# One decay pair moved by a tile, two roots for one, and value products in one block, in a hybrid decoder step

## The diff under test

Three edits. The second decay unit moves in the unit list from behind gate tile 5 to behind gate tile 4, and ScalarE's four exponentials of that pair from behind gate tile 7 to behind gate tile 6. In the latent attention, one inverse root per tile over the 16 sums of queries and keys becomes two of 8 columns, each released by its own sums, and VectorE waits for the first before it scales the queries and for the second before it scales the keys. In the paged stage the value products of a batch, until now half at page 25 and half at page 29 of the next batch, all stand at page 25.

```diff
-            + [(GA, 0), (GA, 1), ("f", 0), (GA, 2), (GA, 3), (GA, 4), (GA, 5), ("f", 1), (GA, 6), (GA, 7), (GA, 8)]\
+            + [(GA, 0), (GA, 1), ("f", 0), (GA, 2), (GA, 3), (GA, 4), ("f", 1), (GA, 5), (GA, 6), (GA, 7), (GA, 8)]\
...
-                        if (b, i) in ((GA, 3), (GA, 7)):
+                        if (b, i) in ((GA, 3), (GA, 6)):
                             exps(0 if i == 3 else 1)
...
             def _(pool):
                 for t in range(TILES):
-                    pool.wait_ge(h_summed, t + 1)
-                    c.inverse_root(pool, rqk[0:rows(t), t % 2].rearrange("p a h -> p (a h)")).then_inc(h_rooted, 1)
+                    for a in range(2):
+                        pool.wait_ge(h_summed, 2 * t + a + 1)
+                        c.inverse_root(pool, rqk[0:rows(t), t % 2, a, :]).then_inc(h_rooted, 1)
...
-                        act.wait_ge(h_summed, t)
+                        act.wait_ge(h_summed, 2 * t)
...
                     step(dve, dve.tensor_reduce(rq, sqq[0:r, :, :], X, ALU.add))
-                    step(dve, dve.tensor_scalar(rq, rq, EPS, None, ALU.add))
+                    dve.tensor_scalar(rq, rq, EPS, None, ALU.add).then_inc(h_summed, 1)
...
-                    dve.wait_ge(h_rooted, t + 1)
+                    dve.wait_ge(h_rooted, 2 * t + 1)
                     step(dve, dve.tensor_tensor(qt, qt, over(rq, 2, QKD), ALU.mult))
...
+                    dve.wait_ge(h_rooted, 2 * t + 2)
                     if t < PT:
                         dve.tensor_tensor(kt[:, :, 0:NOPE], kt[:, :, 0:NOPE], over(rk, 2, NOPE), ALU.mult)
...
-          "maximum": 16, "spread": 18, "shift": (19, 20, 21, 22), "exp": (20, 21, 22, 23), "values": (25, 29),
+          "maximum": 16, "spread": 18, "shift": (19, 20, 21, 22), "exp": (20, 21, 22, 23), "values": (25,),
           "keep": 30, "fold": 33, "add": 34}
     LAST = 35
     RUN = U // len(AT["values"])
```

## The computation

```
z = rmsnorm(x, ln) @ w_in
q_a, k_a, v_a, g_a, f_a, c_q, c_kv, k_r, g_b = split(z)
# gated linear attention: decays
logf = log_sigmoid(f_a @ w_f2 + b_f) / 16          # 256 columns, made as two groups of 128
cum = cumsum(logf) in each chunk of 64 tokens
...                                                # q and k are scaled by exp of cum, less its middle or end
# latent attention: per-head norms
q = rmsnorm((rmsnorm(c_q) @ w_uq), qh_norm)        # 8 heads of 64 + 32
k = rmsnorm(concat(ckv_n @ w_uk, k_r), kh_norm)
# rotation of the last 32 columns, causal softmax attention over the prompt
# samples: for each of the 32 pages of a sample
s = q . k(page);  m_new = max(m, s);  acc = acc * exp(m - m_new) + exp(s - m_new) . v(page)
```

## Baseline

| | before |
|---|---|
| median of three runs | 1843.11 us |
| the profiled execution | 1840.05 us, span 1837.9 us |
| TensorE busy | 1692.6 us (92% of the span) |
| VectorE busy | 1001.8 us (55%) |
| ScalarE busy | 762.8 us (42%) |
| GpSimd busy | 381.8 us (21%) |
| granted TensorE clock, mean | 0.963 |
| TensorE's longest waits: transposes of the latent queries, for VectorE | 16.5 us in 9 waits, longest 8.5 us |
| TensorE's wait for weights in the projection | 5.7 us, one wait |

### Profiler output for the unedited kernel

One profiled execution on the slowest core, in us unless ns is written; L12 is line 12 of the kernel. 1 busy time (PEld: TensorE's weight loads), 2 busy tenths in 40 slices (PEclk: granted clock), 3 DMA queues, 4 the chain that ended last, 5 costly groups with the idle time before them and its releaser, 6 DMA issues. The chain is left out here.

```text
span 1837.9 us, 30896 instructions
## 1 busy us (share of the span) xinstructions
PE 1692.6 (92%) x10659; PEld 1449.3 (79%) x10659; DVE 1001.8 (55%) x1895; ACT 762.8 (42%) x1621; POOL 381.8 (21%) x592
## 2 busy tenths in 40 slices
PE   6999898779799979999999999995897999999998
PEld 5898698545366649999899899994786888989686
DVE  3311610756566655768667677584534655556711
ACT  5313621424445425545455454451323454554400
POOL 1000000423212233323223223220201032233300
PEclk9999998889899979999999999998898999999999
DMA  5112122220200023212223223220522001012421
GB/s 203 45 52 71 64 66 99 79 86 12 75 1 1 1 75 82 75 34 72 72 59 79 63 56 88 54 56 0 189 92 65 26 26 51 26 51 83 130 69 57
DMA packets 127645, 118.95 MB, mean 65 GB/s; under 512 B 47490, under 2 KB 109779, under 8 KB 127123
## 3 DMA queue, kind: packets, MB, share of 16 engines
q1 hardware_dynamic: 122802, 109.61, 20.6%
q10 hardware_dynamic: 4704, 7.59, 1.2%
HBM read 98.23 MB, written 18.91 MB: 64 GB/s over the span
## 5 line engine op out<-in xcount | busy, mean ns | idle before, releaser
L1657 PE MATMUL pg_k<-keys_queries,latents_high 128*128 128x288 f32 x2048 | 376.2, 306 | 0.0
L1657 PEld LDWEIGHTS pg_k<-keys_queries,latents_high 128*128 128x128 f32 x2048 | 296.2, 189 | 0.4 <-issue 0.4
L2251 PE MATMUL rg_z<-x_odd_high,rg_w_parts 128*128 128x364 f32 (+1 forms) x960 | 242.2, 332 | 6.2 <-DVE x_odd_low L213 6.2
L1724 ACT ACTIVATE sq_p<-pg_k 128x512 f32<-128x512 f32 x256 | 153.0, 598 | 224.6 <-PE pg_k L1657 224.6
L1774 DVE TENSOR_REDUCE ss<-sq_p 128x8 f32<-128x512 f32 x256 | 174.9, 683 | 122.5 <-ACT sq_p L1724 121.3
L1657 PE MATMUL pg_k<-keys_queries,latents_low 128*128 128x288 f32 x1024 | 220.0, 296 | 0.0
L2251 PEld LDWEIGHTS rg_z<-x_odd_high,rg_w_parts 128*128 128x128 f32 x960 | 172.0, 190 | 8.4 <-issue 7.9
L1657 PEld LDWEIGHTS pg_k<-keys_queries,latents_low 128*128 128x128 f32 x1024 | 163.7, 188 | 0.0
L2251 PE MATMUL rg_z<-x_odd_low,rg_w_parts 128*128 128x364 f32 (+1 forms) x480 | 158.5, 330 | 0.0
L1769 DVE TENSOR_TENSOR latents_low<-pg_c,latents_high 128x256 fp32r<-128x256 f32 x256 | 107.5, 420 | 49.9 <-ACT latents_high L1717 45.9
L473 PE MATMUL pz<-w_even_high,x_even_high 128*128 128x512 f32 (+2 forms) x288 | 107.2, 373 | 9.0 <-DVE w_even_low L213 5.7
(11 more groups left out here) (396 smaller groups left out, 3233.9 us busy)
## 6 DMA issues: line engine op xcount, KB each, us to landing
cp<-in_cache_ckv SPq DMA_DIRECT2D x256, 128.0 KB, 2.0
w_even<-in_w_in_even SPq DMA_DIRECT2D x24, 256.0 KB, 2.9
wu<-in_w_in_odd SPq DMA_DIRECT2D x10, 512.0 KB, 4.1
wg<-in_w_in_odd SPq DMA_DIRECT2D x10, 512.0 KB, 5.1
kr<-in_cache_kr SPq DMA_DIRECT2D x256, 16.0 KB, 1.8
out_w<-in_w_out_even SPq DMA_DIRECT2D x8, 512.0 KB, 4.7
out_res<-in_x_p SPq DMA_DIRECT2D x8, 512.0 KB, 4.2
mid_x_mid<-out_y SPq DMA_DIRECT2D x8, 512.0 KB, 2.9
```

The costliest lines, as they stand in the source:

```text
L1657: mm = pe.matmul(pk[p % 2][:, a, 0:WIDE + HQ // 2], w[:, p % CS, k, :], WQ[:, b % 2, k, s, a, :], start=(m == 0 and k == 0), stop=(m == 2 ...
L1724: act.activation(sq[:, p % 2, :, :].rearrange("p (a h) w -> p a (h w)", a=2), pk[p % 2][:, :, 0:WIDE], ACT.Square, scale=QKD ** -0.5).then ...
L2251: mm = pe.matmul(pz[z][:, j, 0:m], w[:, k, :], x[:, k, t0:t0 + m], start=(k == 0 and part == 0), stop=(k == KC - 1 and part == 2))
```

## Timing with the edit

The kernel now needs 0.87% less time.

The kernel with the change takes 1828.95 us, the median of ten runs (1821.58 to 1835.64); the kernel before, in ten runs beside it, 1845.26 us (1841.39 to 1849.33). The ratio is 0.9913, with a 95% interval of 0.9900 to 0.9926: about 16 us faster, at least 13.6 us.

A forecast was written before the change was run, and what follows sets the result against it. The prediction took waits between engines to set the end of each edited stage, with TensorE setting the pace in the pages. Its terms of -4, -3.5 and about -0.5 us summed to -8 us: 1835.0 us, range 1829 to 1841 us.

The forecast's parts named there:

- all three terms: Predicted savings by stage: input projection -4 us, latent attention -3.5 us, paged batches about -0.5 us.
- the input projection: Stage where TensorE waits 5.70 and 2.48 us on VectorE around the key and value tiles; claimed -4 us.
- 3.5 us for the second decay pair: Input projection: VectorE's 3.53 us of idling for its product goes, and the chain behind comes 3.5 us earlier.
- the new wait behind the moved product: Input projection: the next gate tile must wait for an eviction, about 1 us, only eating into TensorE's 5.70 us wait.
- the clock, for which 0.5 us was given: Input projection: a matmul takes 0.61 us at a low clock; a shorter wait may give back some 0.5 us.
- The second part: Latent attention: roots of half the columns, estimated at 1.8 us, run under VectorE's work; claimed -3.5 us.
- The last tile: Latent attention: TensorE waits 8.55 us for VectorE in the final tile; claimed a saving of about 2.6 us.
- the other eight tiles: Latent attention: TensorE nearly bound by its own matmuls and ScalarE's evictions there; claimed 0.1 us saved each.
- The third part: Paged batches: number of value products unchanged, TensorE sets the pace, one break less per batch; about -0.5 us in all.
- A break: Paged batches: the interruption between two blocks of value products; one less per batch, about -0.5 us over all batches.
- The strongest rival: Paged batches: evicting engines run dry, seven batches lose about 2 us each, giving 1849 us; slower overall was given 0.04.

## Review

### Why the prediction was right in direction and small in size

1835.0 us was forecast, 8 us less than before, with a range of 1829 to 1841 us; 1828.95 us was measured, 0.05 us below the range's lower edge, and the kernel is 16 us faster than the kernel before in runs beside it (1845.26 us), not 8. No step pointed the wrong way; the sizes of all three terms were too small.

**The main cause of the gain** is the input projection: VectorE's second decay pair starts without a wait, and with it all that hangs on it comes earlier. From the first decay product to the gated attention it is 6.1 us shorter (134.9 to 128.8 us); the forecast was 4 us. Its 3.5 us for the second decay pair came true (VectorE's start moved 4.36 us, 0.9 of it an earlier first product), and so did the new wait behind the moved product (1 us forecast, 0.84 measured), which only shortens a later one. Missing was ScalarE's load of a function table, 1.28 us: it stood right ahead of the last gate tile, for which TensorE waited, and moving the exponentials ahead of gate tile 7 put it off the path. The two make the 4.7 us by which the matmul behind the last gate tile came earlier after the first decay product (55.7 to 51.0 us; 51.0 with the one root put back as well). With the decay unit moved alone that matmul came after 55.7 us, and the kernel was no faster (1843.12 against 1842.24 us); with the exponentials moved alone only the 1.3 us of the table load were gained up to there (1841.95 against 1844.85 us in all). The remaining 1.5 us are the clock, for which 0.5 us was given: TensorE kept 2.4 GHz behind that matmul (clock 1.00 instead of 0.53). They were partly luck: with the one root put back, and both decay edits in place, the low clock was there (0.59), and with the value products alone, and no edit in the projection, it was not (1.00).

**The second part** is the latent attention, 4.7 us shorter (108.3 to 103.6 us; 103.4 with the two roots alone; 108.1 with the one root put back) where 3.5 us was forecast. The last tile was forecast at 2.6 us and gave 2.9. The step that failed is that the other eight tiles would give 0.1 us each: they gave 1.8 us, 1.0 of it in one tile. The forecast's figure fits tiles in the middle of the stage, where TensorE's wait for VectorE (0.7 to 1.0 us) gave way to one of 0.8 us for ScalarE's eviction. At the first transposes the wait was 1.77 us, and there the cycle fell from 11.58 to 10.58 us.

**The third part**, the value products in one block, was forecast at 0.5 us and took 2.1 us from the pages (484.9 to 482.8 us; 482.5 with this part alone). A break costs TensorE 0.22 us by the blocks (7.16 us against twice 3.69) and 0.28 us by the time from batch to batch; the forecast gave it less than 0.1 us. The total alone could not have shown this: with this part alone it was 1842.37 against 1842.24 us, uncertain by 2 us either way. The strongest rival, a page lost per batch as the evicting engines run dry, did not come: TensorE has no wait behind the longer block.

The three stages give 12.9 us of the traces' 14.6, and 11.5 of them (4.7, 4.7 and 2.1) are shown to come from the edits. The rest, and what the medians show beyond it, is not settled: it lies in stages that were not edited, above all 3.2 us in the prompt attention, where the clock differs from run to run.

### What to carry to other kernels

When two engines hand a chain back and forth in program order, moving one engine's step forward can bring nothing until the other's is moved too: follow the chain through both programs and move the pair. A tile in the middle of a stage does not stand for the first one; read the first, a middle and the last cycle apart. And look for what stands in program order right ahead of the instruction that another engine waits for: here a table load cost its whole length there and, one tile sooner, nothing. A stretch without an edit shows how far one trace can be trusted: a gain of the size of the clock's swing needs more than two traces.

### What was not expected of the hardware

The same wait can be followed by either clock level (2.4 or 1.2 GHz). In the prompt attention TensorE waits 2.38 us for VectorE at one place, at the same instruction in every kernel. The timeline before, and then after:

```profile
616.01 1.09 PE L1251 MATMUL att_po<-prT,VB 128*64 128x128 f32 x16 [2.38 <-DVE big L1323]
616.90 0.53 PE L1257 MATMUL att_po<-att_diag,ones 128*64 128x128 f32 x4
617.36 2.93 PE L1223 MATMUL att_s<-KT,QT 96*128 96x384 f32 x4
```

```profile
603.70 1.09 PE L1253 MATMUL att_po<-prT,VB 128*64 128x128 f32 x16 [2.38 <-DVE big L1325]
604.60 0.42 PE L1259 MATMUL att_po<-att_diag,ones 128*64 128x128 f32 x4
604.95 1.56 PE L1225 MATMUL att_s<-KT,QT 96*128 96x384 f32 x4
```

Before, the matmuls behind it ran at about half the pace, 2.93 us for four instead of 1.56; after, they did not. Over all eight traces the stage took 159.5 us in both kernels with two roots, 159.6 us in the one with the decay unit alone, and 161.1 to 162.8 us in the other five. Whether the roots' shift keeps the clock up here or chance does, these runs do not say; the kernel with the decay unit alone, which has one root, shows that it can stay up without them.

An inverse root on GpSimd costs by columns, but not in proportion: 3.53 us for 16 columns on 128 partitions and the same on 64; for 8 columns 1.64 us, or 2.27 us for the keys' root, which follows 0.2 us behind the queries' one. Two of 8 take 3.9 us together; the gain is that the first is done early.
